# A streaming encoder layer pair on eight cores: attention steps emitted in a skewed order, and the K/V finish emitted behind the Q projection

## The chip, the cores and the metric

The kernel runs as one program on the 8 cores of one Trainium2 chip. Each core works on its own data and no core waits for another in the program. The metric is the device time of the slowest core, in microseconds (us).

## The reference, cut to what matters

One inference step of a two-layer encoder with a model width of 1024. Layer A is a recurrent block: RMS norm, a projection to 2 x 1024 columns (a value half and a gate half), a causal convolution of width 4, two block-diagonal gate projections, a first-order linear recurrence over time, a multiplication with the SiLU of the gate, and an output projection with residual. Layer B is a sliding-window attention with 16 query heads, 2 key heads and a head width of 64:

```python
k = rms_norm(u[..., :kw].reshape(B, T, N_KV_HEADS, HEAD_DIM), k_norm)
q = rms_norm(u[..., :qw].reshape(B, T, N_HEADS, HEAD_DIM), q_norm) * (HEAD_DIM ** -0.5)
s = jnp.einsum('bnqkgd,bnskd->bnkgqs', qc, kband) - slopes * dist     # ALiBi, two blocks of 128 keys here
p = jnp.exp(s - m); p = p / (jnp.sum(p, axis=-1) + jnp.exp(sink - m))
x = x + (o * jax.nn.silu(gate)) @ b_w_out
```

There are 4 prompt streams of 4096 frames, and 8 sample streams of 16 new frames each that bring a cache of 128 keys. Each core takes one half of a prompt stream and one sample stream.

## The kernel before, in words

**Tiles.** Time is cut into tiles of 128 frames. A core first runs the recurrence alone over 15 "pre" tiles while it loads the weights. Then come 17 prompt tiles and one sample tile, numbered 0 to 17. Tile 0 only yields keys and values. `phaseA` is layer A of one tile, `phaseB` layer B of one tile. Both are generators: they emit some instructions and `yield`. Tile i's `phaseB` is emitted together with tile i+1's `phaseA`, and only when both are exhausted does the next pair begin.

**Who decides the order.** Each engine executes its instructions in the order in which they were emitted. `run_streams` keeps one planned time for each of the two generators and always advances the one whose time is lower (the first one, `phaseB`, when they are equal); both times begin at zero for every pair. The new time is the planned end of the last piece, from prices written in `SyncMgr.op` (nanoseconds; `sz` is the elements of a row of the output):

```python
if e == "pe":    dur = max(62.0, sz / 2.4 + 6.0)
elif e == "act": dur = 220.0 + 0.83 * sz
elif e == "dve": dur = 165.0 + 1.04 * sz * k     # k 2.1 reciprocal, 2.0 scan, 0.6 copy and tensor_scalar
else:            dur = 150.0 + 2.4 * sz          # pool
...
j = min(range(len(gens)), key=lambda q: times[q])
```

So the yields in a generator decide where the other generator's instructions come between. `_waits` puts semaphore waits ahead of an instruction, for whole named buffers: an instruction that writes a buffer waits for all earlier readers of that buffer, also where they read another half of it.

**Layer A of a tile (`phaseA`, lines 465 to 623).** Load X by DMA on SP's queue; square and sum on ScalarE, scale on VectorE, 8 transposes on TensorE, a copy on ScalarE (`rms_to_T`, line 423); 4 groups of 16 matmuls into PA (value half), a copy to XB; 4 groups into PB (gate half), Tanh on ScalarE (`TG`) and a VectorE product (`SG`); the convolution on VectorE (8 TENSOR_SCALAR, then 24 SCALAR_TENSOR_TENSOR into TA); a copy to XCb; two gate projections with 16 matmuls each (WGA, WGX) and 8 Tanh pieces behind each; VectorE `LA`; two Exp and a Sqrt on ScalarE; VectorE `TI`; one GpSimd product of A2 and TI; 8 scans on VectorE; a product into HG; 16 matmuls with WoutA; and the residual sum into X1 on VectorE, which is the last reader of X and lets the next load of X go.

**Layer B of a tile (`phaseB`, lines 625 to 775).** `rms_to_T` of X1; 8 matmuls with Wkv into PD; the key norm on VectorE and GpSimd into KOUT; then the K/V finish, lines 657 to 667: `k_to_k2` makes KD on VectorE, 2 transposes into PT0, 2 ScalarE copies into K2, and VectorE writes VA. Then the Q projection (4 groups of 16 matmuls into PC), its square on ScalarE (`SQ`), the mean over each head as 2 matmuls with BON into PD with a ScalarE Ln behind each, Exp of it (`RQ`), `QN` on VectorE; the gate projection into PC (16 matmuls of 512 columns), Tanh and `SGB`. Then 4 attention steps of 4 heads each (lines 708 to 756); then 8 transposes, a copy, 16 matmuls with WoutB into PC, the sum into X1, and the store of the tile on SP's queue (line 774).

**One attention step.** For each of the two key blocks: 4 score matmuls into one half of PC, ScalarE Exp into one half of PeT, and a GpSimd product with the ALiBi factors (EA or EB) into one half of PTt, then a yield. PeT and PTt alternate between two buffers from step to step, but the two halves of PeT are one named buffer. Behind both blocks come 8 matmuls with VA into PD and a yield, and then 4 VectorE operations that divide by the sum and multiply with SGB, and a yield.

Of the kernel before, what the change touches and what calls it, by code (L numbers as in the profile page):

```python
# [9 lines left out]
ALU = mybir.AluOpType  # L10
# [8 lines left out]
HD = 64  # L19
# [169 lines left out]
def build(seq=SEQ):  # L189
# [33 lines left out]
    S = SyncMgr(nc, es)  # L223
# [19 lines left out]
    EA, bEA = sb("EA", [128, N_HEADS, 128], BF16)  # L243
    EB, bEB = sb("EB", [128, N_HEADS, 128], BF16)
# [8 lines left out]
    SINKE, bSINKE = sb("SINKE", [128, N_HEADS], F32)  # L253
# [5 lines left out]
    SMO = [sb("SMO%d" % i, [128, 8], F32) for i in range(2)]  # L259
    KM, bKM = sb("KM", [128, 3], F32)  # L260
# [13 lines left out]
    KOUT, bKOUT = sb("KOUT", [128, 128], F32)  # L274
# [350 lines left out]
    def phaseB(tp):  # L625
# [9 lines left out]
        for kc in range(NCH):  # L635
# [18 lines left out]
                                     Ksq[:, 384:512].rearrange("p (k d) -> p k d", k=2),  # L654
                                     GK[:, :].unsqueeze(1).to_broadcast([n, 2, HD]), ALU.mult))
        yield
        k_to_k2(KOUT, bKOUT, K2t, bK2l[cur], cur)
        op("dve", [bKsq, bKM], [bVAl[cur]],
           lambda e: e.tensor_scalar(VAt[:, cur, :, 0:HD], Ksq[:, 128:256].rearrange("p (k d) -> p k d", k=2),
                                     KM[:, kmcol:kmcol + 1], None, ALU.mult))  # L660
        op("dve", [bKM], [bVAl[cur]],
           lambda e: e.tensor_copy(VAt[:, cur, :, HD:HD + 1], KM[:, kmcol:kmcol + 1].unsqueeze(1).to_broadcast([n, 2, 1])))
        if so is not None:
            op("dve", [bKsq], [bVOUT], lambda e: e.tensor_copy(VOUT[:, :], Ksq[:, 128:256]))
            S.dma("sp", so["k"], KOUT[:nv, :], [bKOUT], [])
            S.dma("sp", so["v"], VOUT[:nv, :], [bVOUT], [])
        yield
        if tp["kvonly"]:
            return
        for oc in range(NCH):  # L670
            for kc in range(NCH):
# [33 lines left out]
        yield  # L705
        OGb, bOGb = BB_[3]
        QN3 = v3(QN)
        for step in range(4):
            kvh, hf = step // 2, step % 2
            PeT, bPe = TB[2 + step % 2]  # L710
            PTt, bPTt = BB_[4 + step % 2]
            SMO_, bSMO = SMO[step % 2]
            blocks = ((prev, 0, bPC0, EA), (cur, 1, bPC1, EB))
            for (slot, bank, bBank, E_) in blocks:
                for j in range(4):
                    hh = kvh * 8 + hf * 4 + j
                    oc, par = hh // 2, hh % 2
                    op("pe", [bK2l[slot], bQN], [bBank],
                       lambda e, slot=slot, bank=bank, j=j, oc=oc, par=par, kvh=kvh: e.matmul(
                           PC[:, bank * 512 + j * 128:bank * 512 + (j + 1) * 128], K2t[:, slot, kvh, par, :],  # L720
                           QN3[:, oc, :], start=True, stop=True),
                       inc=(j == 3))
                op("act", [bBank, bMNEG], [bPe],
                   lambda e, bank=bank, PeT=PeT: e.activation(PeT[:, bank * 512:(bank + 1) * 512],
                                                              PC[:, bank * 512:(bank + 1) * 512], AF.Exp, bias=MNEG[:, 0:1]))
                h0 = kvh * 8 + hf * 4
# [16 lines left out]
            op("dve", [bPD, bSINKE], [bSMO],
               lambda e, O3=O3, SMO_=SMO_, h0=h0: e.tensor_tensor(
                   SMO_[:, 0:4].unsqueeze(2), O3[:, :, 64:65], SINKE[:, h0:h0 + 4].unsqueeze(2), ALU.add))
            op("dve", [bSMO], [bSMO], lambda e, SMO_=SMO_: e.reciprocal(SMO_[:, 4:8], SMO_[:, 0:4]))
            TMPO, bTMPO = TB[0]
# [208 lines left out]
```

How the kernel before makes its waits and increments, by code:

```python
    def _waits(self, e, reads, writes):  # L100
        need = {}
        deps = []
        for b in reads:
            if b.w is not None:
                deps.append(b.w)
        for b in writes:
            if b.w is not None:
                deps.append(b.w)
            deps.extend(b.r.values())
        for key, sem, val in deps:
            if key == ("e", "pe") and e == "pe":
                continue
            if key not in need or need[key][1] < val:
                need[key] = (sem, val)
        for key, (sem, val) in need.items():
            if self.waited[e].get(key, -1) >= val:
                continue
            self.eng[e].wait_ge(sem, val)
            self.waited[e][key] = val
# [41 lines left out]
    def dma(self, q, out, in_, reads, writes, **kw):  # L161
        fin = self._est(q, reads, writes, 2500.0)
        self._waits(q, reads, writes)
        slot = self.dcnt[q] % self.NSLOT
        use = self.dcnt[q] // self.NSLOT
        key = ("d", q, slot)
        sem = self.dsem[q][slot]
        if use > 0 and self.waited[q].get(key, -1) < 16 * use:
            self.eng[q].wait_ge(sem, 16 * use)
            self.waited[q][key] = 16 * use
        self.eng[q].dma_start(out=out, in_=in_, **kw).then_inc(sem, 16)
        self.ninst += 1
        self.dcnt[q] += 1
        tok = (key, sem, 16 * (use + 1))
        self.tfin[(tok[0], tok[2])] = fin
        self._record(tok, reads, writes)
```

## Time and profile before

| what | value |
|---|---|
| time, median of 3 runs | 2265.33 us (2255.39 to 2266.91) |
| the profiled execution's own time | 2264.01 us |
| its span on the slowest core (core 1) | 2262.7 us |
| spans of the 8 cores | 2233.4 to 2262.7 us |
| busy: TensorE / weight loads / VectorE / ScalarE / GpSimd | 39% / 29% / 45% / 36% / 11% |
| chain that ended last, by engine | VectorE 26%, TensorE 26%, ScalarE 20%, issue 11%, DMA 10%, GpSimd 4% |
| table loads on ScalarE | 84, of 1283 ns each |

Busy time is the time in which an engine executed something. The chain is the sequence of work that ended last, followed back from the end. Rows of a timeline begin with start and duration in us, then the engine (PE TensorE, PEld its weight loads, DVE VectorE, ACT ScalarE, POOL GpSimd, SPq SyncE's queue), the operation, the tile that is written and the tiles that are read, and how many such instructions are merged; in brackets is the idle time of the engine just before, and what ended it. All compute is recorded under one line of a helper, so rows are told apart by their tiles.

### The profile page before, as it was taken

The page shows a single profiled execution, that of the slowest core. Times are in us where ns is not written, and L with a number is a line of the kernel's source. Part 1 is how long each engine was busy: PE and PEld are TensorE (multiplying, and loading weights), DVE is VectorE, ACT ScalarE, POOL GpSimd, SP SyncE. Part 2 cuts the span into 40 slices and gives each one's busy share as a digit, 9 for nine tenths or more (in the row PEclk, how much of TensorE's full clock was granted, in tenths as well). Part 3 has the DMA queues.
Part 4 walks back from the last instruction along what each step waited for, and adds up shares of the span by engine and source line. Part 5 has one row for each costly group of instructions (what it writes and reads, how often), then busy time and mean ns, then how long its engine had stood idle before and what let it go on. Part 6 is the DMA issues. An engine that isn't in the chain of part 4 may idle for free.

```text
span 2262.7 us, 24788 instructions; the slowest of 8 cores (2233.4 to 2262.7 us)
## 1 busy us (share of the span) xinstructions
PE 876.0 (39%) x8089; PEld 648.0 (29%) x8089; DVE 1013.0 (45%) x2206; ACT 808.1 (36%) x1293; POOL 246.0 (11%) x226
## 2 busy tenths in 40 slices
PE   0111123323322254354364463453453453454444
PEld 0111122223221233233242342332332332332322
DVE  3254455665544434534534444444444444425341
ACT  2122344455532323423423423424423423423232
POOL 0000000000000002202202102102102102112021
PEclk9955566566556576676676676676676676665756
DMA  3433310000000000000000000000000000010100
GB/s 86 114 104 109 121 56 19 19 10 19 10 1 10 1 10 19 1 19 19 1 20 19 1 19 19 1 19 19 1 19 19 1 19 19 1 20 1 14 10 2
DMA packets 28215, 56.16 MB, mean 25 GB/s; under 512 B 11231, under 2 KB 15735, under 8 KB 28087
## 3 DMA queue, kind: packets, MB, share of 16 engines
q1 hardware_dynamic: 28087, 54.57, 8.4%
q8 instruction: 65, 1.06, 0.2%
q14 instruction: 63, 0.52, 0.1%
HBM read 45.93 MB, written 8.75 MB: 24 GB/s over the span
## 4 chain that ended last, share of the span: by engine, by line
DVE 26%; PE 26%; ACT 20%; issue 11%; DMA 10%; POOL 4%; DVEq 1%; another core or an unknown queue 1%; ACTq 0%; SPq 0%; POOLq 0%
DVE TA L64 17%; PE PA L64 12%; PE PC L64 9%; ACT TA L64 8%; ACT TB L64 4%; DVE TB L64 3%; ACT L64 3%; ACT BA L64 3%; DMA X<-xp 3%; DMA TA<-w_in_b 2%; PE PT L64 2%; PE PB L64 2%; POOL TA L64 2%; DVE BA L64 2%; POOL BB L64 2%
## 5 line engine op out<-in xcount | busy, mean ns | idle before, releaser
L64 DVE SCALAR_TENSOR_TENSOR TA<-XB,PVT,TA 128x128 f32<-128x128 f32 x600 | 236.5, 394 | 60.3 <-DVE TA L64 1.4
L64 POOL TENSOR_TENSOR BB<-TB,EA 128x512 bf16<-128x512 f32 x68 | 87.9, 1293 | 701.5 <-ACT TB L64 701.5
L64 PE MATMUL PD<-VA,BB 128*128 128x65 bf16 x512 | 35.3, 229 | 310.7 <-POOL BB L64 310.7
L64 DVE SCALAR_TENSOR_TENSOR TA<-TA,PB 128x1024 f32<-128x1024 f32 x18 | 22.0, 1221 | 295.1 <-ACT TA L64 295.1
L64 PE MATMUL PA<-BA,WinA 128*128 128x128 bf16 x1600 | 138.6, 259 | 28.7 <-ACT BA L64 28.7
L64 ACT ACTIVATE BB<-PT 128x1024 bf16<-128x1024 bf16 x43 | 44.0, 1024 | 273.0 <-PE PT L64 273.0
L64 PE MATMUL PA<-WoutA,BA 128*128 128x512 bf16 x288 | 102.0, 518 | 96.5 <-DVE SMO L64 59.2
L64 PE MATMUL PC<-WinB,BB 128*128 128x512 bf16 x272 | 101.6, 555 | 89.8 <-DVE BB L64 89.8
L64 PEld LDWEIGHTS PA<-BA,WinA 128*128 128x128 bf16 x1600 | 125.9, 120 | 34.4 <-issue 34.4
L64 PE MATMUL PA<-BA,WGA 128*128 128x128 bf16 x400 | 46.6, 309 | 223.3 <-ACT BA L64 223.3
L64 DVE TENSOR_TENSOR_SCAN TA<-TA,HC 128x128 f32<-128x128 f32 x192 | 120.0, 625 | 22.5 <-POOL TA L64 5.8
L64 ACT ACTIVATE TB<-PC,MNEG 128x512 f32<-128x512 f32 x136 | 92.7, 681 | 102.0 <-POOL BB L64 56.2
L64 ACT ACT_TABLE_LOAD x84 | 107.8, 1283 | 49.9 <-PE PA L64 14.6
L64 PEld LDWEIGHTS PD<-VA,BB 128*128 128x128 bf16 x512 | 27.4, 119 | 323.6 <-issue 323.6
L64 PEld LDWEIGHTS PA<-BA,WGA 128*128 128x128 bf16 x400 | 40.7, 143 | 228.9 <-issue 228.9
L64 POOL TENSOR_TENSOR SMB<-SMB,CONSTS 128x1 f32<-128x1 f32 x26 | 14.2, 546 | 771.7 <-DVE SMB L64 771.7
L64 DVE TENSOR_TENSOR SMO<-PD,SINKE 128x4 f32<-128x4 f32 x68 | 10.8, 159 | 188.9 <-PE PD L64 188.9
L64 DVE TENSOR_SCALAR TA<-XB,PVT 128x128 f32<-128x128 f32 x200 | 69.1, 346 | 55.6 <-ACT XB L64 36.3
L64 PE MATMUL PT<-IDB,BB 128*128 128x128 bf16 x344 | 37.6, 274 | 140.2 <-DVE BB L64 130.3
L64 ACT ACTIVATE TA<-PA,BAH 128x128 f32<-128x128 f32 x200 | 73.5, 368 | 43.9 <-PE PA L64 28.8
L64 POOL TENSOR_TENSOR BB<-TB,EB 128x512 bf16<-128x512 f32 x68 | 78.4, 1152 | 96.5 <-ACT TB L64 96.5
L64 ACT ACTIVATE TA<-PB,BXH 128x128 f32<-128x128 f32 x200 | 73.3, 366 | 16.6 <-ACT TA L64 0.7
(141 smaller groups left out, 2033.3 us busy)
## 6 DMA issues: line engine op xcount, KB each, us to landing
X<-xp SPq DMA_DIRECT2D x17, 512.0 KB, 4.0
TA<-w_in_b SPq DMA_DIRECT2D x16, 512.0 KB, 3.7
yp<-X SPq DMA_DIRECT2D x16, 512.0 KB, 2.9
X<-xpre SPq DMA_DIRECT2D x15, 512.0 KB, 3.5
TB<-w_in_a SPq DMA_DIRECT2D x8, 512.0 KB, 5.4
TA<-w_in_a SPq DMA_DIRECT2D x8, 512.0 KB, 3.8
TA<-w_out_a SPq DMA_DIRECT2D x8, 512.0 KB, 3.3
TA<-w_out_b SPq DMA_DIRECT2D x8, 512.0 KB, 3.5
```

Of the source, the lines that this page charges most:

```text
L64: return f(*a, **kw)
```

## The change

Two things are edited in `phaseB`; `phaseA`, the planner and its prices stay.

The K/V finish becomes a local function `k_finish`. In a full tile it is emitted behind the Q projection and `SQ`, with a yield of its own, instead of ahead of the Q projection. A tile that only yields keys and values calls it where it stood.

The attention step is cut into four functions: `st_S` (scores of both blocks), `st_EM` (Exp and product of both blocks, with no yield between the blocks any more), `st_PV` and `st_N` (matmuls with VA, and the normalisation). The order is skewed: the scores of step s+1 are emitted ahead of the `st_PV` of step s, and the `st_EM` of step s+1 ahead of the `st_N` of step s.

```diff
         yield
-        k_to_k2(KOUT, bKOUT, K2t, bK2l[cur], cur)
-        op("dve", [bKsq, bKM], [bVAl[cur]], ...
-        yield
+
+        def k_finish():
+            k_to_k2(KOUT, bKOUT, K2t, bK2l[cur], cur)
+            op("dve", [bKsq, bKM], [bVAl[cur]], ...
         if tp["kvonly"]:
+            k_finish()
+            yield
             return
...
         op("act", [bPC], [bSQ], lambda e: e.activation(SQ[:, :], PC[:, :], AF.Square))
         yield
+        k_finish()
+        yield
         RQ, bRQ = TB[0]
...
-        for step in range(4):
-            kvh, hf = step // 2, step % 2
-            blocks = ((prev, 0, bPC0, EA), (cur, 1, bPC1, EB))
-            for (slot, bank, bBank, E_) in blocks:
...
-                yield
...
+        st_S(0)
+        yield
+        st_EM(0)
+        yield
+        for step in range(4):
+            if step + 1 < 4:
+                st_S(step + 1)
+                yield
+            st_PV(step)
+            yield
+            if step + 1 < 4:
+                st_EM(step + 1)
+                yield
+            st_N(step)
             yield
```

Inside the four functions the instructions are those of before, with the same buffers.

## Rows read from the trace of the kernel before

**Rows 1.** The chain that ended last, loads of X of two tiles: start us, us, what

```profile
1489.50 3.95 DMA X<-xp
...
1574.72 4.13 DMA X<-xp
```

**Rows 2.** The timeline around the end of a tile pair, 1563 to 1571 us

```profile
1563.02 3.57 PE L64 MATMUL PA<-WoutA,BA 128*128 128x512 bf16 x8 [3.92 <-DVE SMO L64]
...
1569.49 1.22 DVE L64 TENSOR_TENSOR X<-X,PA 128x1024 f32<-128x1024 f32 x1 [5.20 <-PE PA L64]
```

**Rows 3.** The timeline at the head of one tile pair, 1485 to 1498 us

```profile
1485.58 1.06 ACT L64 ACTIVATE BB<-X 128x1024 bf16<-128x1024 f32 x1 [2.13 <-DVE X L64]
...
1493.53 1.06 ACT L64 ACTIVATE BA<-X 128x1024 bf16<-128x1024 f32 x1 [1.12 <-DMA X<-xp]
...
1497.75 1.02 ACT L64 ACTIVATE BA<-PT 128x1024 bf16<-128x1024 bf16 x1 [3.07 <-PE PT L64]
```

**Rows 4.** The timeline of the Q stage of that tile pair

```profile
1507.98 1.95 PE L64 MATMUL PB<-BA,WinA 128*128 128x128 bf16 x32
...
1509.77 0.38 PE L64 MATMUL PD<-BB,BON 128*128 128x512 bf16 x1
...
1510.30 0.69 ACT L64 ACTIVATE TB<-PD,EPS_T 128x512 f32<-128x512 f32 x1 [0.98 <-PE PD L64]
...
1512.44 1.06 ACT L64 ACTIVATE TB<-TB 128x1024 f32<-128x1024 f32 x1
1513.51 1.28 ACT L64 ACT_TABLE_LOAD   x1
```

**Rows 5.** The timeline of the same place in the first full tile

```profile
820.43 0.38 PE L64 MATMUL PD<-BB,BON 128*128 128x512 bf16 x1
820.94 1.28 ACT L64 ACT_TABLE_LOAD   x1 [0.96 <-PE PD L64]
822.24 0.69 ACT L64 ACTIVATE TB<-PD,EPS_T 128x512 f32<-128x512 f32 x1
```

**Rows 6.** The timeline of the attention of the same tile pair

```profile
1528.68 1.15 POOL L64 TENSOR_TENSOR BB<-TB,EA 128x512 bf16<-128x512 f32 x1 [29.66 <-ACT TB L64]
1529.92 0.69 ACT L64 ACTIVATE TB<-PC,MNEG 128x512 f32<-128x512 f32 x1 [1.45 <-POOL BB L64]
1530.81 1.15 POOL L64 TENSOR_TENSOR BB<-TB,EB 128x512 bf16<-128x512 f32 x1 [0.98 <-ACT TB L64]
...
1536.92 0.67 ACT L64 ACTIVATE TB<-PC,MNEG 128x512 f32<-128x512 f32 x1
...
1542.99 3.58 ACT L64 ACTIVATE TA<-PB,BXH 128x128 f32<-128x128 f32 x8
...
1547.04 2.20 ACT L64 ACTIVATE TA<-TA 128x1024 f32<-128x1024 f32 x2
...
1551.13 1.15 ACT L64 ACTIVATE TA<-TA,CONSTS 128x1024 f32<-128x1024 f32 x1
...
1552.48 2.34 POOL L64 TENSOR_TENSOR TA<-TA 128x1024 f32<-128x1024 f32 x1 [1.31 <-DVE SMO L64]
```

**Rows 7.** Groups by line: the scans of the pre tiles

```profile
L64 DVE TENSOR_TENSOR_SCAN TB<-TB,HC 128x128 f32<-128x128 f32 x64 | 30.9, 483 | 5.7
```

**Rows 8.** The timeline of the sample tile, whose layer B runs alone

```profile
2204.57 0.37 PE L64 MATMUL PT<-IDB,KD 128*128 128x128 bf16 x2 [3.97 <-DVE KD L64]
...
2228.25 0.69 ACT L64 ACTIVATE TB<-PC,MNEG 128x512 f32<-128x512 f32 x1 [2.22 <-PE PC L64]
...
2233.80 0.69 ACT L64 ACTIVATE TB<-PC,MNEG 128x512 f32<-128x512 f32 x1 [2.73 <-PE PC L64]
...
2249.50 0.60 PE L64 MATMUL PD<-VAS,BB 128*128 128x65 bf16 x8 [4.15 <-POOL BB L64]
...
2251.85 1.01 PE L64 MATMUL PT<-IDB,BB 128*128 128x128 bf16 x8 [1.76 <-DVE BB L64]
...
2254.13 5.06 PE L64 MATMUL PC<-WoutB,BB 128*128 128x512 bf16 x16 [1.26 <-ACT BB L64]
```

More of the change, by code:

```diff
@@ L656, in phaseB @@
         yield
-        k_to_k2(KOUT, bKOUT, K2t, bK2l[cur], cur)
[L658 to L666, printed above, removed]
-        yield
+        def k_finish():
+            k_to_k2(KOUT, bKOUT, K2t, bK2l[cur], cur)
+            op("dve", [bKsq, bKM], [bVAl[cur]],
+               lambda e: e.tensor_scalar(VAt[:, cur, :, 0:HD], Ksq[:, 128:256].rearrange("p (k d) -> p k d", k=2),
+                                         KM[:, kmcol:kmcol + 1], None, ALU.mult))
+            op("dve", [bKM], [bVAl[cur]],
+               lambda e: e.tensor_copy(VAt[:, cur, :, HD:HD + 1], KM[:, kmcol:kmcol + 1].unsqueeze(1).to_broadcast([n, 2, 1])))
+            if so is not None:
+                op("dve", [bKsq], [bVOUT], lambda e: e.tensor_copy(VOUT[:, :], Ksq[:, 128:256]))
+                S.dma("sp", so["k"], KOUT[:nv, :], [bKOUT], [])
+                S.dma("sp", so["v"], VOUT[:nv, :], [bVOUT], [])
         if tp["kvonly"]:
+            k_finish()
+            yield
             return
@@ L707, in phaseB, with st_S @@
         QN3 = v3(QN)
-        for step in range(4):
+        TMPO, bTMPO = TB[0]
+        def st_S(step):
             kvh, hf = step // 2, step % 2
-            PeT, bPe = TB[2 + step % 2]
-            PTt, bPTt = BB_[4 + step % 2]
-            SMO_, bSMO = SMO[step % 2]
-            blocks = ((prev, 0, bPC0, EA), (cur, 1, bPC1, EB))
-            for (slot, bank, bBank, E_) in blocks:
+            for (slot, bank, bBank) in ((prev, 0, bPC0), (cur, 1, bPC1)):
                 for j in range(4):
@@ L722, in phaseB, with st_EM @@
                        inc=(j == 3))
+        def st_EM(step):
+            kvh, hf = step // 2, step % 2
+            PeT, bPe = TB[2 + step % 2]
+            PTt, bPTt = BB_[4 + step % 2]
+            h0 = kvh * 8 + hf * 4
+            for (bank, bBank, E_) in ((0, bPC0, EA), (1, bPC1, EB)):
                 op("act", [bBank, bMNEG], [bPe],
@@ L725, in phaseB @@
                                                               PC[:, bank * 512:(bank + 1) * 512], AF.Exp, bias=MNEG[:, 0:1]))
-                h0 = kvh * 8 + hf * 4
                 op("pool", [bPe, bEA, bEB], [bPTt],
@@ L731, in phaseB, with st_PV @@
                        E_[:, h0:h0 + 4, :], ALU.mult))
-                yield
+        def st_PV(step):
+            kvh = step // 2
+            PTt, bPTt = BB_[4 + step % 2]
             for j in range(4):
@@ L739, in phaseB, with st_N @@
                                                              VAt[:, cur, kvh, :], start=False, stop=True), inc=(j == 3))
-            yield
+        def st_N(step):
+            kvh, hf = step // 2, step % 2
+            SMO_, bSMO = SMO[step % 2]
             O3 = PD[:, 0:260].rearrange("p (j e) -> p j e", e=65)
@@ L743, in phaseB @@
             op("dve", [bPD, bSINKE], [bSMO],
[L744 to L747, printed above, removed]
+               lambda e: e.tensor_tensor(SMO_[:, 0:4].unsqueeze(2), O3[:, :, 64:65], SINKE[:, h0:h0 + 4].unsqueeze(2), ALU.add))
+            op("dve", [bSMO], [bSMO], lambda e: e.reciprocal(SMO_[:, 4:8], SMO_[:, 0:4]))
             op("dve", [bPD, bSMO], [bTMPO],
-               lambda e, O3=O3, SMO_=SMO_, TMPO=TMPO, step=step: e.tensor_tensor(
+               lambda e: e.tensor_tensor(
                    TMPO[:, step * 256:(step + 1) * 256].rearrange("p (j d) -> p j d", j=4), O3[:, :, 0:64],
@@ L752, in phaseB @@
             op("dve", [bTMPO, bSGB], [bOGb],
-               lambda e, TMPO=TMPO, step=step: e.scalar_tensor_tensor(
+               lambda e: e.scalar_tensor_tensor(
                    OGb[:, step * 256:(step + 1) * 256], TMPO[:, step * 256:(step + 1) * 256], 0.5,
                    SGB[:, step * 256:(step + 1) * 256], ALU.mult, ALU.mult))
+        st_S(0)
[12 more added lines that the diff above has]
+            st_N(step)
             yield
```

## The prediction, made before the changed kernel ran

> **What bounds the kernel now.** I read the page first. No engine is busy for half of the span, so no engine's total is the limit; what matters is a chain of waits. Next came that chain. It holds one load of X in each tile pair, 85.22 us apart [rows 1], and it follows layer A all along: load, norm, projections, convolution, Tanh pieces, Exp, Sqrt, scans, WoutA, the residual sum, and then the next load. Layer B is on it only where it holds an engine that layer A wants. Then I read the timeline of one pair, the one that begins at 1485.58 [rows 3], from one X1 sum to the next. Three things are to be seen there. (1) At the end, the sum into X1 ends at 1570.71 (1569.49 and 1.22) [rows 2], but the next load of X is issued behind the store of the tile, which waits for WoutB and its sum on VectorE: the load goes at 1574.72 [rows 1]. (2) ScalarE's square of X for layer A starts 7.95 us after that of layer B (1493.53 against 1485.58) [rows 3]. (3) In the attention, the second Exp of a step waits for the GpSimd product of the first block, since both halves of PeT are one buffer: 1.45 us of idle ScalarE [rows 6].
>
> **Which order results.** No trace shows the new order, so I replayed the planner from the prices in the code, for the order alone; durations below come from rows. In planned ns after the SGB operation: layer A emits its last four half rounds of the convolution at 298.1 an operation, to 4770; layer B emits S(0), EM(0), S(1), PV(0), to 4792. So layer A, lower by 22, emits the copies to XB and XCb, and then EM(1) follows (to 10127). The rest of the replay gives, on ScalarE: EM(0), XB, XCb, EM(1), eight Tanh, EM(2), eight Tanh, EM(3), two Exp, Sqrt, the copy behind the transposes. On VectorE: N(0), N(1), LA, N(2), N(3), TI, four scans, the sum of X1 and PC, four scans, HG. On TensorE, WoutB comes ahead of WoutA. In the Q stage: 2 of the 4 PB groups, the K/V finish, the third PB group, BON and Ln, the fourth PB group, Tanh (TG), and only then Exp (RQ).
>
> **The change part by part**, for a pair of full tiles; a minus is time gained.
>
> *Head: -2.8.* WoutB, its sum and the store no longer stand last, so the next load goes when X1 is summed, and it lands after 3.95 to 4.13 us [rows 1]. Layer A's own norm, which nothing disturbs, takes 4.22 us from the square to the copy behind the transposes (1493.53 to 1497.75) and 1.02 for that copy [rows 3]. Layer B's norm should now take the same, so ScalarE comes free at 4.22 + 1.02 - 0.1 = 5.15 us; X has landed by then, and the square of X starts there and not at 7.95. Bounds: -3.2 where the transposes run at the higher clock, -2.4 where the load is late.
>
> *Q stage: +0.95.* BON is behind one more PB group of 0.9 [rows 4] and two transposes, less the same two transposes ahead: about +0.8 at Ln. K2's two copies fall into ScalarE's wait for BON and cost nothing there; if that cover were gone, 0.85. The K/V finish issues no DMA except in two tiles. Tables: in the order before, an Exp of the fourth attention step follows Sqrt, and its load brings Ln too, so that Ln has none [rows 4]. In the new order Ln is the next table function after Sqrt. The first full tile, where that is so already, shows it: a load of 1.28 us behind the wait for BON, 820.94, and Ln at 822.24 [rows 5]. That is +1.28 at Ln. In return Exp (RQ) stands behind the Tanh and no longer ahead of its load: -1.07 (1512.44 to 1513.51) [rows 4]; QN waits for SG anyway. Sum about +0.95 at QN and so at the convolution. Bounds: -0.35 without the load, +2.2 if it costs twice as much.
>
> The Trainium skill speaks of this (ScalarE: Activation LUTs, "What ACT_TABLE_LOAD costs"): it puts a switch of sets at about 2.66 us, load and drain. This trace has 1.30 from the load's start to Ln [rows 5], and by the page's price the stage would be +2.3.
>
> *Attention: +4.9 at the first scan.* One EM takes ScalarE: Exp to product 0.89 (1529.92 to 1530.81), product to second Exp 1.24 (1528.68 to 1529.92), that Exp 0.67 [rows 6]: 2.8 us, with nothing of layer A between, because the yield there is gone. EM(0) runs while ScalarE has nothing else, as before. From the end of XCb (the Exp behind it starts at 1536.92) the queue is then EM(1) to 1539.7, eight Tanh of 3.58 to 1543.2, EM(2) to 1545.9, eight Tanh to 1549.4, EM(3) to 1552.1, two Exp of 2.2, a load of 1.28, and Sqrt, which ends at 1556.7 [rows 6]. Before, it started at 1551.13 and the GpSimd product began at 1552.48. TI, now queued behind N(3), waits for PV(3): EM(3)'s last product, 1.15 long, starts 0.89 after its Exp and ends at 1553.5; PV starts 0.26 behind a product, and from there to N's end it is 2.2 (2249.50 to 2251.85, less 0.15) in the sample tile [rows 8], so N(3) ends at 1556.0 and TI, estimated like the sum into X1 at 1.2, at 1557.2. So the product starts at 1557.35, or +4.9. Queued behind the stalled Exp are layer A's Tanh, Exp and Sqrt, and for those wait LA, TI, the product and the scans. Bounds: +3.5 and +5.6, should TI not bind or PV be late.
>
> *Tail: +0.3.* The scans start at about 1559.9; alone they take 0.54 us each (483 ns in the pre tiles [rows 7], with the gap). After four, at 1562.1, VectorE waits for WoutB: from N's end to WoutB's end the sample tile takes 7.5 (2251.70 to 2254.13 + 5.06) [rows 8], which gives 1563.5. Then the sum of X1 and PC (1.22, as with PA [rows 2]), four scans, HG at 1.2: WoutA starts 8.6 us after the first scan, against 8.0 before (the product's end and 0.2, 1555.0 [rows 6], to 1563.02 [rows 2]). Then WoutA is undivided but starts from idle: 5.06 as in the sample tile at the least, and 8 x 0.446 (the first eight in [rows 2]) doubled, 7.1, at the most; I take 6.0 and 0.15, against 6.47 to the sum of X1 [rows 2]. Bounds -2.0 (WoutB in time, WoutA 5.06) and +3 (both 7.1).
>
> Sum for a pair: -2.8 + 0.95 + 4.9 + 0.3 = +3.35. Of the 16 pairs with a full layer B, 15 have all of it: +50. The first has no head and has the load already: -0.3 + 4.9 + 0.3 = +4.9. The sample tile's layer B runs alone at the end and gains: WinB no longer waits 3.97 for KD [rows 8]; a step is 5.55 (2228.25 to 2233.80 [rows 8]) and becomes 1.24 + 0.89 + 1.2 = 3.3, three times, -6.8; Ln's load and K2 copies +1.4. Together, with 0.1 from the head, -9.5. The total is +45.7 on the profiled execution's own 2264.0, which lies 1.3 under the median of the runs: **2309 us**.
>
> **The rivals.**
>
> *EM(1) is emitted ahead of XCb* (no change). The point is the 22 ns above. Then EM(1) runs in ScalarE's idle time during the convolution and EM(2) while WGA is computed, and one EM of 2.8 leaves layer A's chain: attention +2.1, a pair +0.55, total 8 + 2 - 9.5, about 2265. For it: so thin a margin in a replay. Against it: both sums contain only prices written in the code.
>
> *The ScalarE stall is hidden* (faster). The Tanh queue would have to have slack that the timeline does not show, or the order to put the EMs into ScalarE's idle times. With attention at 0 a pair gives -1.55, and the total is 15 x -1.55 - 9.5, or 2231. It decides at an attention term of 2.05: 15 x (c - 1.55) + c - 9.5 = 0. For it: ScalarE is busy for only 36% of the span. Against it: from 1536.92 to Sqrt's end at 1552.28 two Tanh rows, two Exp, load, Sqrt and three Exp of steps are 13.8 of 15.4 us [rows 6], so there is nothing to hide in.
>
> *The moved load costs twice* (slower still). If Ln were held by as much again as the load, 1.28 [rows 5], 15 pairs and the sample tile give +20: 2329. Against it: Ln followed the load by 0.02 us in that row. This is the nearest to the skill's price for a switch.
>
> **How the numbers follow.** Half a per cent, 11 us, is about what this kernel's runs can tell from no change. The forecast case has 0.63 and its own range is 2283 to 2332, from attention between +3.5 and +5.6 with the tail between -1 and +1, since TensorE's clock rose within each such run of 16 here [rows 2, 8]. EM(1) ahead: 0.14. Stall hidden: 0.16. Load twice: 0.07. Slower by over 0.5% is 0.63 + 0.07 = 0.70; within it 0.14; faster 0.16. The range 2262 to 2332 leaves out the hidden stall and little at the top.
>
> **What would show it.** In the changed profile: loads of X about 88.5 us apart, issued at once behind the sum of X1; a table load between BON and the first Ln in each tile; Tanh (TG) ahead of Exp (RQ); on ScalarE Exp, 1.45 us idle for GpSimd, Exp, as a block between the Tanh groups; Sqrt about 4.4 us later after SGB than before; VectorE idle between scans, waiting for PC. The prediction is wrong if the scans start less than 2 us later after SGB than before, if layer A's copies follow EM(1), or if the load of X still waits for a store.

## The result, and the profile after

| | before | changed |
|---|---|---|
| median of 10 runs each, us | 2262.14 | 2299.2 |
| ratio of the times | | 1.0176, 95% interval 1.0149 to 1.0203 |
| profiled execution's own time, us | 2264.01 | 2296.79 |
| its span, us | 2262.7 (core 1) | 2295.5 (core 2) |
| from one load of X to the next, median over the 8 cores, us | 85.3 | 88.8 |

The change costs 1.8%. The forecast was 2309 us, with 2283 to 2332 as its own range. In all pairs but the last, every engine has the order that the prediction worked out. The rows below are of core 2 of the changed kernel. The pair shown first, from the load at 1427.20, is one of the longer kind that this section comes to at its end (91.9 us from load to load and not 88.7); its order is that of the others.

The timeline at the head of a tile pair (start and duration in us):

```profile
1425.90 1.22 DVE L64 TENSOR_TENSOR X<-X,PA 128x1024 f32<-128x1024 f32 x1 [5.62 <-PE PA L64]
1427.20 0.33 SPq L171 DMA_DIRECT2D X<-xp  x1
1427.22 1.06 ACT L64 ACTIVATE BB<-X 128x1024 bf16<-128x1024 f32 x1 [17.67 <-DVE X L64]
...
1432.00 1.05 ACT L64 ACTIVATE BA<-X 128x1024 bf16<-128x1024 f32 x1
```

The next load of X is issued straight behind the sum into X1, with no store and no WoutB ahead of it. Layer A's square starts 4.78 us after layer B's (1432.00 less 1427.22); before it was 7.95 [rows 3]. No idle time stands ahead of it: X has landed, and ScalarE's own queue sets it.

The timeline of the Q stage of the same pair:

```profile
1449.65 1.28 ACT L64 ACT_TABLE_LOAD   x1 [0.30 <-PE PT L64]
1450.95 0.69 ACT L64 ACTIVATE TB<-PD,EPS_T 128x512 f32<-128x512 f32 x1
1451.78 0.59 PE L64 MATMUL PD<-BB,BON 128*128 128x512 bf16 x1 [2.48 <-ACT TB L64]
...
1454.15 1.28 ACT L64 ACT_TABLE_LOAD   x1 [0.95 <-PE PB L64]
1455.45 1.02 ACT L64 ACTIVATE TA<-PB 128x1024 f32<-128x1024 f32 x1
1456.37 1.05 ACT L64 ACTIVATE TB<-TB 128x1024 f32<-128x1024 f32 x1
```

A table load stands ahead of Ln in every full tile, and TG (1455.45) comes ahead of RQ (1456.37). The second BON waits 2.48 us for the Ln that the load holds back, and with it the fourth PB group, queued behind it on TensorE.

The timeline of the attention of the same pair:

```profile
1480.19 0.69 ACT L64 ACTIVATE TB<-PC,MNEG 128x512 f32<-128x512 f32 x1 [1.45 <-POOL BB L64]
1480.77 3.58 ACT L64 ACTIVATE TA<-PA,BAH 128x128 f32<-128x128 f32 x8
...
1486.93 0.69 ACT L64 ACTIVATE TB<-PC,MNEG 128x512 f32<-128x512 f32 x1 [2.00 <-POOL BB L64]
1487.52 3.58 ACT L64 ACTIVATE TA<-PB,BXH 128x128 f32<-128x128 f32 x8
...
1493.12 0.69 ACT L64 ACTIVATE TB<-PC,MNEG 128x512 f32<-128x512 f32 x1 [1.45 <-POOL BB L64]
1493.71 2.19 ACT L64 ACTIVATE TA<-TA 128x1024 f32<-128x1024 f32 x2
...
1497.22 1.15 ACT L64 ACTIVATE TA<-TA,CONSTS 128x1024 f32<-128x1024 f32 x1
...
1498.99 2.34 POOL L64 TENSOR_TENSOR TA<-TA 128x1024 f32<-128x1024 f32 x1 [3.82 <-DVE TA L64]
```

Three times ScalarE stands idle for 1.45 to 2.00 us between the two Exp of a step, and layer A's Tanh groups, its Exp and its Sqrt are queued behind. The page's groups show the same as a sum (busy us, mean ns, then the idle time just before and what ended most of it): ScalarE's wait for GpSimd's product is the last number of each row, first in the kernel before, then in the changed one:

```profile
L64 ACT ACTIVATE TB<-PC,MNEG 128x512 f32<-128x512 f32 x136 | 92.7, 681 | 102.0 <-POOL BB L64 56.2
...
L64 ACT ACTIVATE TB<-PC,MNEG 128x512 f32<-128x512 f32 x136 | 92.6, 684 | 149.4 <-POOL BB L64 105.3
```

The timeline of the tail of the same pair:

```profile
1506.79 1.22 DVE L64 TENSOR_TENSOR X<-X,PC 128x1024 f32<-128x1024 f32 x1 [3.11 <-PE PC L64]
1507.93 2.24 DVE L64 TENSOR_TENSOR_SCAN TA<-TA,HC 128x128 f32<-128x128 f32 x4
...
1511.72 5.88 PE L64 MATMUL PA<-WoutA,BA 128*128 128x512 bf16 x16 [5.04 <-DVE BA L64]
1517.78 1.22 DVE L64 TENSOR_TENSOR X<-X,PA 128x1024 f32<-128x1024 f32 x1 [6.21 <-PE PA L64]
```

The sum of X1 and PC stands between the two groups of four scans and waits 3.11 us for WoutB (2.26 in the shorter pair of the view by stretches below). TensorE in turn stands idle for 5.04 us ahead of WoutA, which then takes 5.88 us; before, its first eight took 3.57 [rows 2].

Not foreseen: of the 104 pairs (13 on each of the 8 cores) 19 are about 91.9 us long instead of 88.7, and core 2 has four of them. Two neighbouring pairs of core 2, one of each kind, in the view by stretches (length, busy us of each engine, PEclk the granted clock of TensorE):

```profile
1696.93:1785.60 88.67, 43.37 (x370) 29.33 (x372) 34.74 (x78) 31.36 (x48) 13.90 (x12) 0.69 0.03 12
1785.60:1877.48 91.88, 47.32 (x370) 30.93 (x372) 34.90 (x78) 31.36 (x48) 13.91 (x12) 0.65 0.03 12
```

VectorE, ScalarE and GpSimd are busy equally long in both; only TensorE is busy 4 us longer, for the same 370 instructions, at a granted clock of 0.65 instead of 0.69. The timeline of the long pair, the second of the two, shows where it begins:

```profile
1810.18 0.58 PE L64 MATMUL PD<-BB,BON 128*128 128x512 bf16 x1 [2.48 <-ACT TB L64]
1810.56 1.91 PE L64 MATMUL PB<-BA,WinA 128*128 128x128 bf16 x16
...
1817.54 6.57 PE L64 MATMUL PC<-WinB,BB 128*128 128x512 bf16 x16 [5.07 <-DVE BB L64]
```

Behind the 2.48 us of idle time TensorE came back at the lower of its two levels (1.2 and 2.4 GHz): BON took 0.58 us and not 0.38, the fourth PB group 1.91 and not 1.05 as in the short pair, the gate 6.57 and not 5.36. The granted clock of these two groups is 0.5 in the long pair (1810.18 to 1812.4) and 1.0 at the same place of the short one (1721.47 to 1722.8), behind the same 2.48 us.

### The profile page after: what moved, and what is told of

It reads as the page before. It is cut to its first block, busy times and chain, and to the rows that moved or that the text cites. A ratio compares the mean times of both kernels' runs of the same rounds, so it can differ in the third digit from the quotient of the medians.

```text
span 2295.5 us, 24812 instructions; the slowest of 8 cores (2279.4 to 2295.5 us)
## 1 busy us (share of the span) xinstructions
PE 927.2 (40%) x8052; PEld 662.4 (29%) x8089; DVE 961.3 (42%) x2206; ACT 804.8 (35%) x1293; POOL 246.0 (11%) x226
## 3 DMA queue, kind: packets, MB, share of 16 engines
q8 instruction: 65, 1.06, 0.2%
HBM read 45.93 MB, written 8.75 MB: 24 GB/s over the span
## 4 chain that ended last, share of the span: by engine, by line
PE 26%; DVE 25%; ACT 19%; issue 15%; DMA 7%; POOL 5%; DVEq 1%; ACTq 1%; another core or an unknown queue 0%; SPq 0%; POOLq 0%
DVE TA L64 15%; PE PC L64 10%; PE PA L64 10%; ACT TA L64 8%; POOL BB L64 4%; ACT TB L64 4%; DVE TB L64 3%; PE PT L64 3%; PE PB L64 2%; DMA TA<-w_in_b 2%; ACT L64 2%; ACT BB L64 2%; ACT BA L64 2%; DVE BB L64 2%; DVE BA L64 2%
## 5 line engine op out<-in xcount | busy, mean ns | idle before, releaser
L64 ACT ACTIVATE TB<-PC,MNEG 128x512 f32<-128x512 f32 x136 | 92.6, 684 | 149.4 <-POOL BB L64 105.3
L64 PE MATMUL PA<-BA,WinA 128*128 128x128 bf16 x1600 | 131.1, 250 | 28.9 <-ACT BA L64 28.7
L64 ACT ACTIVATE BB<-X 128x1024 bf16<-128x1024 f32 x26 | 27.4, 1053 | 326.6 <-DVE X L64 320.8
L64 PEld LDWEIGHTS PA<-BA,WinA 128*128 128x128 bf16 x1600 | 119.1, 115 | 35.0 <-issue 35.0
L64 PE MATMUL PC<-WinB,BB 128*128 128x512 bf16 x271 | 94.8, 527 | 79.6 <-DVE BB L64 79.5
L64 PE MATMUL PC<-BB,K 128*128 128x128 bf16 x512 | 65.7, 279 | 128.3 <-ACT TB L64 80.4
L64 DVE TENSOR_TENSOR_SCAN TA<-TA,HC 128x128 f32<-128x128 f32 x192 | 92.6, 482 | 59.4 <-POOL TA L64 44.6
L64 PE MATMUL PC<-WoutB,BB 128*128 128x512 bf16 x255 | 95.0, 553 | 27.9 <-ACT BB L64 27.9
L64 PEld LDWEIGHTS PA<-WoutA,BA 128*128 128x128 bf16 x288 | 35.6, 128 | 185.5 <-issue 176.1
L64 PE MATMUL PC<-BB,WinB 128*128 128x128 bf16 x1088 | 87.3, 246 | 0.0
```

Of the source, the lines that this page charges most:

```text
L64: return f(*a, **kw)
```

## The experiments

All intervals are 95%, all pair lengths run from one load of X to the next (the median over the cores, unless a mean is named). Each ratio is against runs of the kernel before beside it. Rows are of core 2. Where stages are compared as medians, these are over the 13 pairs behind the first on all 8 cores, 104 in all, and the stages are those of the table in the next section.

**1. The deferred finish alone.** The four steps are emitted as before.

```diff
-        k_to_k2(...); op("dve", [bKsq, bKM], [bVAl[cur]], ...); yield     # ahead of the Q projection
+        k_finish(); yield                                                 # behind SQ
```

> The deferred K/V finish alone, with the attention steps in the old order. The prediction's theory: the finish costs next to nothing in a full pair, because the order of the attention keeps an Exp behind Sqrt and so Ln needs no load of its own: +0.8 at Ln for one more PB group ahead of BON, -1.07 because Exp (RQ) falls behind Tanh's load, so 0 to -0.3 us for each of 16 pairs; the sample tile gains 3.8 (WinB no longer waits for KD). Total 2252 to 2259 us against 2262 of before. Rival: the deferral itself is what made the change slow (BON behind a further PB group, K2's copies ahead of Ln): +1 to +2 us a pair, 2274 to 2290 us.

Ratio 0.9936 (0.9911 to 0.9962). The pair stays at 85.3 us; what is gained lies at the ends: the first two pairs (155.6 us instead of 158.2 between loads) and the last pair with the sample tile (146.2 from the last load to the last store in the mean over the cores, where before has 156.0, from 151.3 to 161.9). The total fell by about 15 us, more than the 3 to 10 expected. So this half of the change does no harm by itself.

**2. The skewed steps alone.** The K/V finish stands ahead of the Q projection.

> The skewed attention alone, with the K/V finish in the old place. The prediction's theory: this carries the whole slowdown. Pairs 3.5 to 4.2 us longer than before (loads of X about 89 us apart), Ln with a load of 1.28 us ahead of it, and all of that load on the path, since Exp (RQ) still stands ahead of Tanh's load; the sample tile gains 5 to 6 us. Total 2297 to 2308 us, so not under the full change's 2299 by more than noise. Rival: half or more of the slowdown is the finish's, then 2262 to 2285 us.

Ratio 1.0398 (1.0345 to 1.0450), a pair of 92.2 us. That is 3.4 us more than the whole change, and the expectation missed it. The timeline of its Q stage shows where it begins:

```profile
1552.45 1.28 ACT L64 ACT_TABLE_LOAD   x1 [0.96 <-remote]
...
1553.75 0.69 ACT L64 ACTIVATE TB<-PD,EPS_T 128x512 f32<-128x512 f32 x1
...
1554.58 0.38 PE L64 MATMUL PD<-BB,BON 128*128 128x512 bf16 x1 [2.48 <-ACT TB L64]
...
1554.80 3.34 PE L64 MATMUL PB<-BA,WinA 128*128 128x128 bf16 x32
```

The load ahead of Ln is there too, so it comes from the skew, and now two PB groups stand behind BON's wait and take 3.34 us for 32 matmuls, where 32 of them at the higher clock took 1.95 [rows 4]. The two halves of the change don't add: the deferred finish gives nothing to the order before and 3.4 us a pair to the skewed one, since it lets a third PB group go ahead of BON. The Q stage itself holds 1.3 of the 3.4 (19.55 us against 18.22, medians); the rest lies in the head (+0.4), from SG to SGB (+0.7, the gate 6.32 us and not 5.36) and in the tail (+0.8).

**3. Two names for the halves of PeT.** The whole change, but each half of PeT is tracked as a buffer of its own, so that the second Exp of a step doesn't wait for the product of the first half.

```diff
-op("act", [bBank, bMNEG], [bPe], ...);              op("pool", [bPe, bEA, bEB], [bPTt], ...)
+op("act", [bBank, bMNEG], [bPeH[step % 2][bank]], ...); op("pool", [bPeH[step % 2][bank], bEA, bEB], [bPTt], ...)
```

> The full change, but the two halves of PeT are two named buffers, so the second Exp of a step no longer waits for the first product. Durations and values are the same. The prediction's theory: the 1.45 us wait in each step is what holds layer A's queue on ScalarE. With it gone a step takes 1.3 us of ScalarE and not 2.8, Sqrt comes some 5 us earlier after the copy to XCb, the GpSimd product some 4.3 us earlier (then TI behind the last normalisation binds), and loads of X come about 84.5 us apart: 2225 to 2240 us in total. Rival: the steps are held by GpSimd's 9.2 us of products and not by the wait, or TensorE binds: then the pairs stay at 87 to 89 us and the total at 2280 to 2300 us.

Ratio 0.9873 (0.9824 to 0.9921), a pair of 85.4 us. In its timeline the Exp come as pairs or fours without idle time:

```profile
1601.02 2.83 ACT L64 ACTIVATE TB<-PC,MNEG 128x512 f32<-128x512 f32 x4 [2.38 <-PE PC L64]
...
1616.53 1.26 ACT L64 ACTIVATE TB<-PC,MNEG 128x512 f32<-128x512 f32 x2
```

The edit also changed the planner's order, which the expectation did not foresee: the four Exp of 1601.02 are steps 0 and 1, so EM(1) is now ahead of the copies to XB and XCb, as in the prediction's first rival, and the Tanh groups are cut in two. The rows tell the two apart. From the copy to XCb,

```profile
1610.83 1.04 ACT L64 ACTIVATE BA<-TA 128x1024 bf16<-128x1024 f32 x1
...
1614.89 1.75 ACT L64 ACTIVATE TA<-PA,BAH 128x128 f32<-128x128 f32 x4 [3.02 <-PE PA L64]
```

it is 4.06 us to the first Tanh, where the pair of the changed kernel shown above has 3.65 with EM(1) between (1477.12 to 1480.77): the earlier EM(1) gained nothing there, since ScalarE then waits for WGA. What is shorter is the stretch from the first Tanh to Sqrt's end, 13.5 us and not 17.6 (1614.89 to 1628.42; 1480.77 to 1498.37), where the waits of 2.00 and 1.45 were. These 4.1 us are where the gain of 3.4 us a pair comes from; the wait alone, with the order held, was not tried. The attention is still 2.65 us longer than before (31.95 and 29.3, medians), and in the pair shown the last 16 operations of the convolution take 10.36 us beside four GpSimd products, against 8.75 beside two in the changed kernel. The pair is as long as that of the kernel before; the 1.3% by which the total is shorter lies at the ends.

**4. The yield between the blocks back.** The whole change, with a yield behind each block's product, so that layer A's pieces can come between.

```diff
         def st_EM(step):
             for (...):
                 op("pool", [bPe, bEA, bEB], [bPTt], ...)
+                yield          # and st_EM(...) is called by "yield from"
```

> The full change, but with the yield between the two blocks of a step put back, so that layer A's Tanh and Exp come between the two Exp of a step again. The prediction's theory: the missing yield is what moved the wait into layer A's chain. The attention term falls from about +5 to about 0 or +1, an Exp of the last step stands behind Sqrt again and Ln needs no load, and the gain at the head (the load of X no longer behind the store) stays in part: loads of X 82.5 to 84.5 us apart, 2210 to 2240 us. Rival: the skew itself (scores ahead, normalisation behind) is what costs: 2275 to 2300 us.

Ratio 1.0131 (1.0062 to 1.0201), a pair of 88.7 us: a miss, and by its total the rival. The yield does fill the hole, and Ln needs no load, but its timeline has a new hole:

```profile
1564.71 1.28 ACT L64 ACT_TABLE_LOAD   x1
1566.00 0.69 ACT L64 ACTIVATE TB<-PC,MNEG 128x512 f32<-128x512 f32 x1
1566.89 1.15 POOL L64 TENSOR_TENSOR BB<-TB,EA 128x512 bf16<-128x512 f32 x1 [4.25 <-ACT TB L64]
1568.00 2.34 POOL L64 TENSOR_TENSOR TA<-TA 128x1024 f32<-128x1024 f32 x1
...
1580.35 3.19 PE L64 MATMUL PC<-WoutB,BB 128*128 128x512 bf16 x7 [1.92 <-ACT BB L64]
...
1583.34 2.17 PE L64 MATMUL PA<-WoutA,BA 128*128 128x512 bf16 x8
```

The planner now puts step 3's first Exp behind Sqrt. Its product stands ahead of layer A's product on GpSimd's queue, so Sqrt's result, there at 1564.69, is used from 1568.00 on: 3.3 us for which the scans wait. The tail is longer as well, 18.5 us and not 15.3 (medians): HG ends at 1579.65, but the first half of WoutB is ahead of WoutA on TensorE's queue, so WoutA starts 4.8 us behind the last scan and not 1.55. The gain went into two queues, not into nothing.

**5. An early Ln.** The whole change, with a 128x1 Ln behind the copy ahead of WoutB, so that Ln's table is loaded where ScalarE has nothing else to do.

```diff
         op("act", [bPT0], [bOGT], lambda e: e.activation(OGT[:, :], PT0[:, :], AF.Copy))
+        op("act", [bEPS], [bLND], lambda e: e.activation(LND[:, 0:1], EPS_T[:, 0:1], AF.Ln))
```

> The full change, with one Ln of a 128x1 constant behind the copy of the transposed attention output, so that the table load falls where ScalarE waits for nothing urgent and the first Ln of the next tile needs none. Theory: the moved load costs 1.28 us a pair on the path, and more where TensorE's idle time behind BON lets its clock fall (the pairs of 91.9 us). Loads of X 87.4 to 87.8 us apart in nearly all pairs, total 2264 to 2280 us. Rival one, the load costs twice its length: 86.2 us and 2250 us. Rival two, the load is hidden anyway: no change, 2295 to 2303 us.

Ratio 1.0132 (1.0116 to 1.0149), against 1.0176 for the change. The pair stays at 88.8 us; only the long ones of 91.9 are gone. The product SG does come 1.2 us earlier after the sum into X1 (28.5 us and not 29.7, medians), but the gate takes 6.02 us instead of 5.36, WoutB 6.16 instead of 5.73 and WoutA 5.71 instead of 5.50, and the gain is given back. By the pair this is the second rival, no change, but not because the load is hidden. The idle time ahead of the second BON is 0.98 us now and not 2.48.

**6. The skew alone, with the early Ln.**

> The skewed attention alone, with the early Ln. The skew alone came out at 92.2 us between loads of X, 3.5 more than with the deferred finish. Theory: what the finish saved there is the cost of the load, because one more PB group stands ahead of BON and not behind it at the lower clock. Without the load the two PB groups behind BON run at the higher clock again (1.95 and not 3.35 us): 87.5 to 89 us, 2270 to 2300 us. Rival: the order of the PB groups costs by itself, and only the 1.28 of the load go: 90.5 to 91 us, 2320 to 2330 us.

Ratio 1.0210 (1.0186 to 1.0233) and a pair of 88.8 us, where the skew alone had 92.2. In this order the load is worth 3.4 us a pair, though it lasts 1.28. By the medians the Q stage gives 2.4 of it, the load and the two PB groups at the lower clock; the other 1.0 lies in the head, from SG to SGB and in the tail. The total lies 7 us above the range expected.

**7. The sum of X1 and PC behind HG.** The whole change, but layer B's last VectorE piece waits in the planner until HG is emitted.

```diff
+        while tp.get("partner") is not None and not EVENTS.get(("hg", tp["partner"])):
+            yield "blocked"
         op("dve", [bX1c, bPC], [bX1c, bPC0, bPC1], ...)
```

> The full change, but the sum of X1 and PC is emitted behind HG and no longer between the scans. Theory: VectorE's wait for WoutB (about 3.1 us) and the sum (1.2) leave layer A's chain, -4.3 us a pair; and WoutA then follows WoutB after a gap of about 1 us and not 5, so it keeps the higher clock and takes 3.6 and not 5.3 us, -1.7. Loads of X 82.5 to 83.5 us apart, total 2195 to 2220 us. Rival one, WoutA starts slow all the same: 84.5 us, 2230 us. Rival two, the wait only moves to TensorE, because WoutA is queued behind WoutB: 87 to 89 us, 2280 to 2300 us.

Ratio 0.9908 (0.9892 to 0.9925), a pair of 85.4 us and not 82.5 to 83.5. Scans and WoutA are as expected: 8 scans in one stretch of 4.59 us and WoutA in 3.61 us behind a short hole. But the second WinA group takes 1.91 us, the fourth PB group 1.57, the gate 5.54 and WoutB 5.92, and these take about 2 us back; and the wait that left the path is 2.26 us in the shorter pair shown above, where the expectation took 3.1 from the long one.

**8. All three edits together** (3, 5 and 7).

> The full change with the three edits together: named halves of PeT, the early Ln, the sum behind HG. Theory: the terms add up, except that the wait for WoutB is 1.6 us and not 3.1 once the halves are named: 85.4 - 1.3 (load) - 2.8 (wait and sum) - 1.7 (WoutA at the higher clock) = 79.6 us between loads of X, total 2130 to 2155 us, faster than both kernels. Rival: with layer A's queue on ScalarE gone, the convolution on VectorE and TensorE bind and a part is not had: 82 us or more, 2170 us or more.

Ratio **0.9645** (0.9631 to 0.9660), median 2181.45 us, a pair of 81.8 us: the fastest kernel here, 3.6% under the one before, but above the range expected and by its total in the rival's. It has experiment 3's order, with EM(1) ahead of XCb.

**9. Idle matmuls in TensorE's holes.** To see whether the clock takes the terms back, matmuls that nobody reads (BON with rows of WoutB into PD) were added to three of the kernels; they leave the order on all other engines alone.

```diff
+def fill(n, dst, bdst):      # priced at nothing in the planner
+    for i in range(n):
+        op("pe", [bWoutB, bBON], [bdst],
+           lambda e, i=i: e.matmul(dst[:, 0:512], BON[:, :], WoutB[:, i % NCH, 0:512], start=True, stop=True))
+fill(18, PD, bPD)            # behind WoutB's second half; in the third run also ahead of the gate
```

The whole change with 18 of them behind WoutB:

> The changed kernel with 18 idle matmuls (BON with a row of WoutB into PD, 512 columns, read by nobody) behind WoutB in every full tile, where TensorE waits 5.04 us for HG; the order on the other engines is that of the changed kernel. Theory (the lower clock takes terms): WoutA runs at the higher clock, 3.6 us instead of 5.3, and a pair is 1.7 shorter, 87.0 us instead of 88.7, about 2276 us. Rival one: the next stages are slowed as in the kernel with the late sum, and the pair stays at 88.7, about 2299. Rival two: the idle matmuls run at the lower clock themselves (18 of 0.446 are 8.0 us for a hole of 5.0) and WoutA starts 3 us later: 90 us and over, about 2340.

Ratio 1.0122 (1.0093 to 1.0150), a pair of 88.7 us: the first rival. In its timeline

```profile
1251.52 1.91 PE L64 MATMUL PA<-BA,WinA 128*128 128x128 bf16 x16
...
1270.21 5.54 PE L64 MATMUL PC<-WinB,BB 128*128 128x512 bf16 x16 [5.07 <-DVE BB L64]
...
1315.98 4.05 PE L64 MATMUL PD<-WoutB,BON 128*128 128x512 bf16 x18
1321.18 3.61 PE L64 MATMUL PA<-WoutA,BA 128*128 128x512 bf16 x16 [1.16 <-DVE BA L64]
```

WoutA runs at the higher of the two clock levels, 3.61 us where the same pair of the changed kernel has 5.53. Of this 1.9, the third and fourth groups of the projections take 0.9 back (1.91 and 1.27 us instead of 1.24 and 1.06), the fourth PB group 0.5 (1.58 instead of 1.05), the gate 0.2 and WoutB 0.2: 1.8 in all. The product SG already comes 1.4 us later after the load of X. No pair of 91.9 us is left.

With the early Ln and 18 behind WoutB:

> The changed kernel with the early Ln and the same 18 idle matmuls behind WoutB. In the kernel with the early Ln alone WoutA took 5.72 us. Theory: 3.6 here, and a pair of 86.7 us instead of 88.8, about 2262 us; the 1.28 of the load that the early Ln saved is then kept, and this kernel is faster than the one with the idle matmuls alone by at least 0.3 us a pair. Rival: both stay at 88.8 us, about 2295: the clock is not what takes the saved load back.

Ratio 1.0082 (1.0053 to 1.0111): 88.6 us on the median, some pairs 85.7, a mean of 88.3. Mostly the rival: WoutA takes 3.61 us, but in the pair looked at the gate takes 6.55 and WoutB 6.19. In the mean the pair is 0.5 us shorter than with the idle matmuls alone, where the theory asked for 0.3 at least.

With 18 more ahead of the gate:

> The kernel with the early Ln and the idle matmuls behind WoutB, and 18 more ahead of the gate projection, where TensorE waits for QN. With the early Ln alone the gate took 5.95 us instead of 5.36. Theory: the gate at the higher clock takes 3.6 us, SGB comes 2.3 us earlier, VectorE's wait for it in the middle of the convolution goes (0.56 us in the changed kernel) and the scores start earlier: 86 us a pair or less, about 2250. Rival: the convolution on VectorE sets the stage, and a shorter gate gives at most 0.6 us a pair.

Ratio 1.0005 (0.9981 to 1.0028), a mean pair of 86.4 us. With both holes filled the gate and WoutA both take 3.61 us and WoutB 5.2 (4.66 in one pair looked at, 6.16 in the next), and 2.4 of the 88.8 us of experiment 5 are gone; the granted clock of the first of these pairs is 0.72. The gate is 2.4 us shorter, but from SG to SGB only 0.4 are gained (9.8 to 9.4, medians): there the rival was right, and the gain is in the tail (15.8 to 12.7). Pair and total lie just above what was expected. So what experiment 5 saved was given back in these holes: kept at the higher level, TensorE returns it and more. It takes both holes; the one ahead of WoutA alone didn't do it.

Last, experiment 8's kernel with idle matmuls ahead of the gate, of the last matmuls with VA, of the transposes and of WoutB (the last three into PB):

> The kernel with all three edits (two names, early Ln, late sum) with 18 idle matmuls ahead of the gate, 8 ahead of the last matmuls with VA, 4 ahead of the transposes behind them and 3 ahead of WoutB. The gate took 6.33 us and WoutB 5.93 there, but WoutA waited for HG and not for WoutB, and VectorE waited only 0.66 us for SGB. Theory (those two matmul groups are not on the path of that kernel): the gate and WoutB come to about 3.6 to 4.5 us and the pair gains 0.7 at most, 81.1 us, 2165 to 2182 us in all. Rival: they are on it, and the pair falls by 2 to 4 us, 2115 to 2150.

Ratio 0.9892 (0.9864 to 0.9920), a pair of 85.3 us: slower than experiment 8 by 3.5 us a pair, which neither theory had. The timeline of experiment 8's kernel from step 3's last product to WoutA,

```profile
1512.92 1.16 POOL L64 TENSOR_TENSOR BB<-TB,EB 128x512 bf16<-128x512 f32 x1
...
1514.33 0.60 PE L64 MATMUL PD<-VA,BB 128*128 128x65 bf16 x8 [4.39 <-POOL BB L64]
...
1519.03 5.94 PE L64 MATMUL PC<-WoutB,BB 128*128 128x512 bf16 x16 [1.34 <-ACT BB L64]
...
1526.78 3.61 PE L64 MATMUL PA<-WoutA,BA 128*128 128x512 bf16 x16 [1.81 <-DVE BA L64]
```

and that of the one with the idle matmuls:

```profile
1288.22 1.16 POOL L64 TENSOR_TENSOR BB<-TB,EB 128x512 bf16<-128x512 f32 x1
...
1289.46 3.19 PE L64 MATMUL PB<-WoutB,BON 128*128 128x512 bf16 x7 [3.86 <-POOL BB L64]
...
1292.44 0.64 PE L64 MATMUL PD<-VA,BB 128*128 128x65 bf16 x8
...
1296.71 3.61 PE L64 MATMUL PC<-WoutB,BB 128*128 128x512 bf16 x16 [0.62 <-ACT BB L64]
1304.57 1.44 PE L64 MATMUL PA<-WoutA,BA 128*128 128x512 bf16 x3 [4.24 <-DVE BA L64]
1306.23 4.67 PE L64 MATMUL PA<-WoutA,BA 128*128 128x512 bf16 x12 [0.22 <-issue]
```

Two things cost. WoutB takes 2.3 us less, but nobody waited for it: WoutA waits for HG. The hole ahead of WoutA grows from 1.81 to 4.24 us, and WoutA, which is on the path, comes back at the lower level and takes 6.3 us instead of 3.61 (1304.57 to 1310.90); the tail grows by 2.6 us (9.94 to 12.55, medians). And the idle matmuls ahead of the last matmuls with VA do not fill the hole: they start when the last product is there, run at the lower level and hold these matmuls back, which start 3.07 us behind that product's end and not 0.25 (medians; 1292.44 behind 1289.38). N(3), TI and the scans wait for them, and the attention grows by 2.15 us (32.16 to 34.31). The Q stage and the stretch from SG to SGB give 1.3 back. So the run does not tell whether a faster gate and WoutB alone would have cost anything but WoutA's clock. Its pair has the higher granted clock (0.74 against 0.69) and is the longer one.

## Why the prediction was right, point by point

The terms of one pair of full tiles, from the shorter of the two pairs of core 2 in the view by stretches, against the same stages of the pair of [rows 3] of the kernel before. The stages begin at layer B's square (which follows the sum into X1 at once), WinA, SG, SGB, the first scan and the sum into X1: 1485.58, 1498.92, 1516.00, 1525.74, 1555.03 and 1569.49 before, 1696.94, 1707.09, 1725.31, 1734.68, 1769.39 and 1784.30 in the changed kernel.

| term | predicted, us | measured, us |
|---|---|---|
| head (layer B's square to WinA) | -2.8 | -3.2 (13.34 to 10.15) |
| Q stage (WinA to SG) | +0.95 | +1.14 (17.08 to 18.22) |
| SG to SGB | not priced | -0.4 (9.74 to 9.37) |
| attention (SGB to the first scan) | +4.9 | +5.4 (29.29 to 34.71) |
| tail (first scan to the sum into X1) | +0.3 | +0.45 (14.46 to 14.91) |
| sum | +3.35 | +3.45 |

As medians over the 104 pairs the five are -3.3, +1.1, -0.4, +5.1 and +0.8.

And of the whole, from one sum into X1 (X and PA) to the next, as means over the 8 cores:

| part | predicted, us | measured, us |
|---|---|---|
| first full pair | +4.9 | +3.5 (84.98 to 88.49) |
| 13 pairs behind it | +43.6 (13 x 3.35) | +51.7 (1110.2 to 1161.9) |
| the two last pairs | +6.7 (2 x 3.35) | -5.8 (184.9 to 179.2) |
| sample tile alone, to its store | -9.5 | -9.3 (67.9 to 58.6) |
| sum | +45.7 | +40.1 |

The medians of the runs, which go by the slowest core, differ by 37.1 us. Of the prediction's own range, 2283 to 2332, the upper end follows from its bounds (0.7 more each for attention and tail, 16 times); the lower does not: 1.4 and 1.3 less, 16 times, give 2266.

**The head** was right in kind and 0.4 too small. X was in time, and layer B's transposes went at the upper clock level (0.61 us for the eight), as in the lower bound of the term.

**The Q stage** was right as a sum. The moved load is there and costs 1.30 us from its start to Ln, as in [rows 5]. The Trainium skill (ScalarE: Activation LUTs, "What ACT_TABLE_LOAD costs") puts a switch at about 2.66 us, about 1.28 for the load and 1.38 for a drain. The trace agrees on the load, 1.28 us, and shows no such drain between it and Ln (1449.65 to 1450.95). But the price of the load alone was not a price of the pair: taken away by itself it gave 0 in a typical pair (experiment 5), and 3.4 us where two PB groups stood behind it (experiments 2 and 6). The prediction added the duration of the load, and held TensorE's matmuls behind it as fixed. The kernel before showed the other price already: in its first full tile, of [rows 5], the 32 PB matmuls behind BON took 3.42 us (823.29) and not 1.95.

**The attention** carried the verdict, as predicted. That the stalled Exp are what holds layer A's queue is shown by the rows, and by experiment 3, whose order differs too: without the wait the pair is 3.4 us shorter, 2.4 of them in the attention and 1.05 in the tail (medians), but 2.65 of the attention's term are left. The term came out 0.5 higher, of which 0.55 is one of the three waits, 2.00 us instead of 1.45: GpSimd's product took 1.70 us there and not 1.15, beside VectorE's LA. Sqrt starts 30.5 us after SGB and not 25.4, 5.1 later where 4.4 was named as the sign. The rival that this stall is hidden falls: the term is over 5 where it needed less than 2.05, and ScalarE's wait for GpSimd went from 56.2 to 105.3 us. In the sum against that rival the prediction counted three Exp of steps between 1536.92 and Sqrt's end where the timeline has four, so 14.5 and not 13.8 of the 15.4 us were taken; that is in its favour.

**The tail** was right as a sum of two errors. In this pair VectorE waited 2.3 us between the scans and not the 1.4 that the prediction's times give (1562.1 to 1563.5), since WoutB took 5.3 and not 5.06; in the pair shown above it took 6.17 and the wait was 3.1. Against that, WoutA took 5.3 where 6.0 was taken. The 8.6 us from the first scan to WoutA was 9.4 (1769.39 to 1778.82); the terms that the prediction names for it add up to 8.2.

**The rival EM(1) ahead of XCb** did not happen in the other pairs: 22 ns of planned time held. In the very last pair, where layer A is the sample's, the planner did put EM(1) first. That pair should have cost 3.35 and became shorter, 89.2 us in the mean over the cores and not 95.5, though both spread widely (85.1 to 95.9, and 91.1 to 101.0). The sign is the rival's; that the order did it wasn't tried.

**What failed** are two terms of the total, +8.1 and -12.5 us off, which cancel in great part: that the total came within 10 us is luck to this extent. One is the two last pairs: priced like all others at 6.7, they gave 5.8 back. Part of that is in the kernel before, where both pairs hold up to 10 us on some cores that the profile puts down to another core or an unknown queue (95 to 101 us against 85.2 and 94.4 on core 4), and cores 2 and 4 of the changed kernel still hold some 4 us of this kind; what those waits are stays open. The other is the 19 long pairs, 3.2 us each and so 7.6 us in the mean over the cores, of which the one shown begins with the hole behind the first BON. The prediction let TensorE's clock in at two places only, the head's transposes and WoutA's start from idle; in the rows shown it also acts behind the holes ahead of the second BON, of the gate and of WoutB, and holes are what this change moves. The first pair came 1.4 lower for a related reason: in the order before, it has the load too, and two PB groups behind BON at the lower level; the deferred finish frees one of them, and the product SG comes 1.4 us sooner after the load of X.

What stays open is why a given hole ends at the lower level in one pair and not in the next, as in the two pairs of the view by stretches. The runs show that it happens and what it costs, not what decides it.

## What to carry to other kernels

Before steps are moved in a pipeline, look for waits inside the moved block that other work used to fill: here a buffer name shared by two halves made ScalarE wait 1.45 us a step, and giving the halves two names, which also let the planner put a step earlier, turned a loss of 1.8% into a gain of 1.3%. In a kernel whose TensorE is busy for 40% of the span, price a moved wait with the matmuls behind it at both clock levels, and look at which hole opens next when a matmul group off the path gets shorter. Idle matmuls are work too: put ahead of matmuls that were waiting, they held these back by 2.8 us. An edit that shows nothing alone may be worth 3.4 us a pair beside another, so try the likely ones together too. And when an edit changes what the planner knows, read the new order before the time is put down to the edit.

## What the runs showed of the hardware

The typical pairs of the kernels without idle matmuls lie near four lengths, 81.8, 85.3, 88.8 and 92.2 us, some 3.4 us apart, though the edits were worth anything from 1 to 6 us by their rows. Experiment 9 loosens this: with the holes ahead of the gate and of WoutA filled, pairs of 85.2 to 87.5 us appear. A higher granted clock is not a shorter time: experiment 9's last kernel has 0.706 in the mean on core 2, the highest of all kernels, and is 2.6% slower by the ratios than experiment 8's, with 0.671. And the scans, 625 ns each in the kernel before, took 482 in the changed one, where no GpSimd product runs beside them (1501.44 to 1503.69, behind the product of 1498.99).
